# Router masks from unscaled logits, two tiles of them ahead of the last output matmuls, and a new order at the end of attention

## The chip, the cores and the metric

The kernel is one program on 1 core of a Trainium2 chip. The core has engines that run side by side and wait for each other through semaphores: TensorE (PE, matmuls and transposes), VectorE (DVE), ScalarE (ACT), GpSimd (POOL), and SyncE (SP), which here only issues DMAs. The metric is the device time of one execution in microseconds (us); lower is better. The median of three runs is 588.94 us (588.57 to 591.16).

## The reference

One decoder layer over 512 tokens of width 1024, all in float32. Cut to what matters:

```python
xn = rms_norm(h, g_mix);  u_a, v_a, q_b, k_b, v_b = split(xn @ w_in)
y_a = rms_norm(mixer_a(u_a, v_a, ...), g_out_a)      # gated mixing in chunks of 128 tokens
y_b = rms_norm(mixer_b(q_b, k_b, v_b, ...), g_out_b) # attention, 8 heads of 64
h   = h + concatenate([y_a, y_b]) @ w_out
hn  = rms_norm(h, g_ffn)
g_prob = softmax(hn @ w_group);  g_sel = top 1 of 4 groups
e_prob = softmax(the 8 expert logits of that group);  top 2 of them, weights normed to sum 1
h   = h + sum over the 2 chosen experts of weight * (silu(hn @ w_gate) * (hn @ w_up)) @ w_down
h   = h + (p @ w_ple) * sigmoid(rms_norm(h, g_ple) @ w_ple_gate)
```

There are 32 experts in 4 groups of 8. Each has a gate, an up and a down matrix of 1 MB each, so the experts' weights are 96 MB.

## The kernel before, in words

The 512 tokens are 4 tiles of 128 (`NT = 4`). Each stage goes over the tiles. There is no scheduler: every engine has its own instruction list, written by hand, and runs it strictly in that order. What an engine waits for is a semaphore count (`wait_ge`).

**Input projection and attention.** Matmuls of float32 data are made as three matmuls of an upper and a lower part of both sides (`hi`, `lo`). ACT writes the upper parts, DVE subtracts to get the lower parts. Attention runs in 16 steps (`STEPS`, variable `s`), one for each pair of heads and tile. In a step PE makes the scores of step s+1, some filler work, the transposes of the probabilities (`turned(s)`), and the product with the values of step s-1 (`values(s - 1)`); DVE scales the probabilities (`scale_probs`, L1252 and L1255) and takes the row maximum of the next step (`row_max`, L1246); ACT makes the exponentials (`exps`, L1002) and copies the turned probabilities (`turned_probs`, L1012). The filler of steps 11 to 14 is mixer A: `mixing` on PE (L680), `mixed` on DVE (L1260), the transposes of its rows (`turned_y_a`, L688), their upper part on ACT (`rows_of_y_a`, L1032) and their lower part on DVE (`lower_tile`, L1273). The lower part of `w_out` (`lower_out`, L1279, eight rows k of it) also lies on DVE in these steps. `y_a_rows` (L703) are the first output matmuls, of tile 0's y_a part.

**Output projection.** Unit n = 2t + half is tile t, columns 0 to 511 or 512 to 1023. Each unit has a y_a part (w = 0) and a y_b part (w = 1), each of 12 matmuls (L779) in a PSUM bank of its own; the semaphore `wo_done` counts parts, so 16 in all. The row norms of y_a and y_b are applied when DVE adds the parts to `h` (L1334, L1337). Squares for these norms come from ACT (L1069 for y_a; L1028 for y_b, then 16 matmuls with a column of ones, L740). Before tile 1 starts, PE transposes the first tile of `p` (L797), which needs the DMA of `p` (L423). While PE works on tile t it also transposes `h` of tile t-1 (L753) and multiplies by the router's weights (`logits`, L764).

**Routing.** For each tile DVE computes 1/rms of the rows (`rsqrt`, a chain of 12 small instructions), scales the logits by it (L1325, L1326), and scales the rows themselves (`scaled_rows`, L1172), which go to DRAM (`hn_rows`). After the last tile DVE makes 0/1 masks of the group and of the two best experts (`one_hot_of_max`, L1356 to L1373), PE turns these into ranks (L825, L828), DVE into positions and one-hot matrices (L1381 to L1409), PE into lists of rows for each round (L837), DVE into indices (`gidx` for gathers, `sidx` for scatters). POOL then gathers the rows from `hn_rows` by `gidx` (L516).

**Experts.** The experts' weights lie in a ring of 6 slots (3 pairs) in SBUF that takes the room of x, w_in, w_out and y_a, y_b. Each round treats 32 rows for each expert of a pair: DVE copies the gathered rows (L1434), PE transposes (L848) and multiplies by gate and up (L861), then by down (L875). There are 28 rounds in the profile. When the last round of a pair has made its gate and up products, SP refills the pair (`refill`, L374 to L380). The first fill of the ring waits until the memory is free; the part that the change touches is

```python
            sp.wait_ge(wo_done, 4 * NT)
            load_gate(0)
            load_down(0)
            load_static(1)
```

## Time and profile before

| | us |
|---|---|
| median of 3 runs | 588.94 (588.57 to 591.16) |
| the profiled execution | 586.44, its span 584.7 |
| PE busy | 492.8 (84% of the span) |
| DVE, ACT, POOL busy | 241.8, 191.4, 76.9 |
| DMA packets' time on the main queue | 56.4% of 16 engines' span |
| mean granted TensorE clock | 0.944 |

The span runs from the first to the last instruction; the time of an execution is 1.74 us more. Busy shares are means over stages with different limits: up to about 250 us the kernel projects and attends, from about 250 to 290 us it routes and fills the ring, and then the experts' rounds run until about 515 us. In the rows below a time at the start of a row is us from the start of the span; "x64" is a count of instructions; what stands in brackets is the idle time of the engine just before the row and what ended it.

### The profile page before, as it was taken

The page shows a single profiled execution, that of the slowest core. Times are in us where ns is not written, and L with a number is a line of the kernel's source. Part 1 is how long each engine was busy: PE and PEld are TensorE (multiplying, and loading weights), DVE is VectorE, ACT ScalarE, POOL GpSimd, SP SyncE. Part 2 cuts the span into 40 slices and gives each one's busy share as a digit, 9 for nine tenths or more (in the row PEclk, how much of TensorE's full clock was granted, in tenths as well). Part 3 has the DMA queues.
Part 4 walks back from the last instruction along what each step waited for, and adds up shares of the span by engine and source line. Part 5 has one row for each costly group of instructions (what it writes and reads, how often), then busy time and mean ns, then how long its engine had stood idle before and what let it go on. Part 6 is the DMA issues. An engine that isn't in the chain of part 4 may idle for free. (4 is left out here: it accounts for less than half of the span.)

```text
span 584.7 us, 10509 instructions
## 1 busy us (share of the span) xinstructions
PE 492.8 (84%) x3941; PEld 331.1 (57%) x3942; DVE 241.8 (41%) x585; ACT 191.4 (33%) x378; POOL 76.9 (13%) x136
## 2 busy tenths in 40 slices
PE   6999999999876989987688889889876548838896
PEld 6888877777535868853244445445432224417685
DVE  4389562579564255466111111111110001155972
ACT  5464348869773211113111111111110001156220
POOL 2000000000000000001133333333331103310000
PEclk9999999999987889989799999999997779969999
DMA  8530312030440340069999999999999999957001
GB/s 327 152 135 10 144 35 111 22 123 2 183 177 0 127 162 36 37 283 410 356 408 423 424 424 424 371 416 410 361 421 425 427 423 424 389 207 296 36 37 72
DMA packets 39656, 141.02 MB, mean 241 GB/s; under 512 B 8880, under 2 KB 9904, under 8 KB 31440
## 3 DMA queue, kind: packets, MB, share of 16 engines
q1 hardware_dynamic: 34544, 131.77, 56.4%
q0 software_dynamic: 4800, 8.41, 3.8%
q10 hardware_dynamic: 288, 0.53, 0.2%
...
## 5 line engine op out<-in xcount | busy, mean ns | idle before, releaser
L861 PE MATMUL ps<-mem 128*32 128x256 f32 x1792 | 110.4, 401 | 27.9 <-DMA mem<-in_w_up_e 21.6
L861 PEld LDWEIGHTS ps<-mem 128*32 128x32 f32 x1792 | 65.1, 116 | 82.0 <-issue 33.4
L1449 DVE TENSOR_TENSOR mem<-mem,ps 128x128 f32<-128x128 f32 x28 | 8.1, 288 | 192.8 <-ACT mem L1103 192.8
L875 PE MATMUL ps<-mem 128*32 128x512 f32 x448 | 53.9, 596 | 12.8 <-ACT mem L1105 11.9
L596 PE MATMUL ps<-hi,hi 128*128 128x512 f32 x160 | 64.3, 402 | 0.0
L596 PE MATMUL ps<-hi,lo 128*128 128x512 f32 x160 | 62.6, 391 | 0.0
L596 PE MATMUL ps<-lo,hi 128*128 128x512 f32 x160 | 62.3, 390 | 0.0
L1103 ACT ACTIVATE mem<-ps 128x128 f32<-128x128 f32 x28 | 7.8, 278 | 119.6 <-PE ps L861 119.6
L1108 ACT ACTIVATE mem<-ps 128x512 f32 x28 | 16.7, 597 | 63.3 <-PE ps L875 63.3
L516 POOL DMA_INDIRECT mem<-hn_rows,gidx x4 | 4.2, 1046 | 240.5 <-DMA hn_rows<-mem 233.0
L596 PEld LDWEIGHTS ps<-hi,hi 128*128 128x128 f32 x160 | 30.1, 188 | 6.7 <-DVE lo L1181 1.1
L596 PEld LDWEIGHTS ps<-hi,lo 128*128 128x128 f32 x160 | 30.0, 188 | 6.5
L596 PEld LDWEIGHTS ps<-lo,hi 128*128 128x128 f32 x160 | 30.1, 188 | 5.7
L1190 DVE SCALAR_TENSOR_TENSOR lo<-raw,g,hi 128x512 fp32r<-128x512 f32 x40 | 27.1, 746 | 13.3 <-ACT hi L949 13.1
L516 POOL DMA_INDIRECT mem<-hn_rows,gcol x28 | 29.4, 1051 | 24.0 <-POOL gcol L532 24.0
L875 PEld LDWEIGHTS ps<-mem 128*32 128x32 f32 x448 | 13.9, 108 | 32.8 <-issue 31.5
L543 POOL DMA_INDIRECT y_rows<-mem,scol x28 | 28.9, 1031 | 24.4 <-POOL scol L540 15.7
L922 PE MATMUL ps<-wpg_hi,hi 128*128 128x512 f32 x64 | 25.4, 397 | 3.4 <-DVE hp_lo L1481 3.4
L974 ACT ACTIVATE mem<-ps,rs 128x512 f32<-128x512 f32 x20 | 13.7, 686 | 40.2 <-PE ps L596 37.6
L949 ACT ACTIVATE hi<-raw,g 128x512 fp32r<-128x512 f32 x40 | 25.3, 713 | 0.0
L923 PE MATMUL ps<-wpg_lo,hi 128*128 128x512 f32 x64 | 25.0, 390 | 0.0
L924 PE MATMUL ps<-wpg_hi,hp_lo 128*128 128x512 f32 x64 | 25.0, 390 | 0.0
...
## 6 DMA issues: line engine op xcount, KB each, us to landing
...
mem<-in_w_down_e SPq DMA_DIRECT2D x12, 512.0 KB, 10.3
...
```

The lines of the kernel that those rows point to most:

```text
L516: pool.indirect_dma_start(out=xg[:, 512 * b:512 * b + 512], out_offset=None, in_=hn_half, in_offset=bass.IndirectOffsetOnAxis(ap=col, axis=0),
L543: pool.indirect_dma_start(out=y_half, out_offset=bass.IndirectOffsetOnAxis(ap=scol[:, b:b + 1], axis=0), in_=ya[:, 512 * b:512 * b + 512], ...
L596: last = mm(ps[4 + m % 2][:, :], a[:, k, t * P:t * P + P], b[:, n % 2, k], start=(k == 0 and a is x_hi and b is win_hi), stop=(k == KD - 1 ...
L861: last = mm(ps[0][64 * c + BLK * s:64 * c + BLK * s + BLK, 0:256], xgT[:, k % 4, at:at + BLK], two[s][:, 0:2, k * FF + c * P:k * FF + c * ...
L875: last = mm(ps[2][64 * half + BLK * s:64 * half + BLK * s + BLK, :], aT[:, 64 * c + BLK * s:64 * c + BLK * s + BLK], two[s][:, 2, c * D + ...
L922: mm(ps[n % 4][:, :], hp_hi[:, t % 2, k], upper, start=(k == 0), stop=False)
L923: mm(ps[n % 4][:, :], hp_hi[:, t % 2, k], lower, start=False, stop=False)
L924: last = mm(ps[n % 4][:, :], hp_lo[:, t % 2, k], upper, start=False, stop=(k == KD - 1))
L949: e_.activation(win_hi[:, n % 2, k], win[:, n % 2, k], ACT.Copy, scale=g3[:, 0, k:k + 1])\
L974: e_.activation(chunks[c][:, t], ps[4 + m % 2][:, :], ACT.Gelu_apprx_tanh if c < 2 else ACT.Copy, scale=rs[:, 0, t:t + 1]).then_inc(proj_e ...
L1108: e_.activation(ya[:, bass.ds(r % 2 * 512, 512)], ps[2][:, :], ACT.Copy).then_inc(ya_ready_moe, 1)
L1190: v.scalar_tensor_tensor(out=win_lo[:, n % 2, k], in0=win[:, n % 2, k], scalar=g3[:, 0, k:k + 1], in1=win_hi[:, n % 2, k], op0=ALU.mult, o ...
```

## The change

- SP: of the ring's first fill six pieces (gate of expert 0, 1, 2, 4, up of 4, down of 0) wait for `wo_done` 14 and not 16.
- The router's weights are loaded with row j * 128 + p on partition p, in pieces of 16 and 128 bytes; a second copy of `g_ffn` is loaded in that order (`gk`). The transposes of `h` for the router then read 128 neighbouring columns.
- PE: the first mixing matmul needs one eviction less (`proj_ev`). `y_a_rows(0)` stands behind `turned(14)` and `values(13)`. The matmuls with ones are 4, of squares summed over j by DVE (`sum_of_squares`), and stand inside the first y_b part. In the last tile both y_a parts come first, and the transposes of the last rows come in two halves. The product of p and `w_ple` (L814, eight parts) uses four banks in place of two, and its fifth part stands behind the matmuls of L837. The first pair's rounds have a loop of their own.
- ACT: the upper parts of y_a's rows are made ahead of `turned_probs`; the squares of y_a in steps 14 and 15; the last tile's squares in two halves; it also scales and stores the last tile's rows.
- DVE: lower parts of y_a's rows ahead of the rest of steps 13 and 14, four rows of `w_out`'s lower part one step later; logits are copied unscaled, and `masks(0, 2)` runs before the last tile's updates, `masks(2, 4)` after them. The scale is applied to the differences that go into the exponentials. Of the two index lists `sidx` comes first, and `gidx` is `sidx` with its upper bits masked off; POOL's gathers wait for `gidx` alone.

The core of the diff:

```diff
+                     (gk[:, :], g_ffn[0].rearrange("(k p) -> p k", p=P)),
+                     (wr[:, :, 0:NG], w_group[0].rearrange("(k p) n -> p k n", p=P)),
+                     (wr[:, :, NG:], w_expert[0].rearrange("(k p) n -> p k n", p=P))]
...
+            sp.wait_ge(wo_done, 4 * NT - 2)
+            load_gate(0)
+            load_gate(1)
+            load_down(0)
+            load_gate(4)
+            load_up(4)
+            load_gate(2)
             sp.wait_ge(wo_done, 4 * NT)
-            load_gate(0)
...
-            pool.wait_ge(idx_ready, 1)
+            pool.wait_ge(gidx_ready, 1)
...
+            pool.wait_ge(idx_ready, 1)
...
-                    pe.wait_ge(proj_ev, 5 * NT)
+                if g < 2:
+                    pe.wait_ge(proj_ev, 5 * NT - 1 + g)
...
-                if s == 14:
-                    pe.wait_ge(exp_done, 2 * s + 2)
-                    y_a_rows(0)
                 turned(s)
                 if s:
                     values(s - 1)
+                if s == 14:
+                    y_a_rows(0)
...
-                pe.wait_ge(ysq_ready, 4)
+                pe.wait_ge(ysum_ready, 3)
                 for t in range(NT):
-                    for j in range(4):
-                        last = mm(ps[6][:, t:t + 1], ysq[:, j, t * P:t * P + P], ones1[:, :],
-                                  start=(j == 0), stop=(j == 3))
+                    last = mm(ps[6][:, t:t + 1], ysq[:, 0, t * P:t * P + P], ones1[:, :], start=True, stop=True)
...
+            def turned_h(t, parts=(0, 1)):
+
+                for part in parts:
+                    pe.wait_ge(h_ready, 2 * NT - 1 + part if t == NT - 1 else 2 * t + 2)
+                    if t:
+                        pe.wait_ge((hta_ready, htb_ready)[part], t)
+                    for j in range(4 * part, 4 * part + 4):
...
+            def output_part(n, w, ks):
...
+            pe.wait_ge(yblo_ready, 4)
+            output_part(0, 1, (4, 5, 6))
+            squares_of_y_b()
+            output_part(0, 1, (7,))
+            output_part(1, 1, (4, 5, 6, 7))
+            transposes_of_p(0)
...
+                pe.wait_ge(h_ready, n - 1)
+                output_part(n, 0, (0, 1, 2, 3))
+                turned_h(t - 1)
+                output_part(n, 1, (4, 5, 6, 7))
+                logits(t - 1)
+                pe.wait_ge(h_ready, n)
+                output_part(n + 1, 0, (0, 1, 2, 3))
+                output_part(n + 1, 1, (4, 5, 6, 7))
...
+            pe.wait_ge(h_ready, n - 1)
+            output_part(n, 0, (0, 1, 2, 3))
+            turned_h(NT - 2)
+            pe.wait_ge(h_ready, n)
+            output_part(n + 1, 0, (0, 1, 2, 3))
+            logits(NT - 2)
+            output_part(n, 1, (4, 5, 6, 7))
+            output_part(n + 1, 1, (4, 5))
+            turned_h(NT - 1, (0,))
+            output_part(n + 1, 1, (6, 7))
+            turned_h(NT - 1, (1,))
+            transposes_of_p(NT - 1)
...
-                if n >= 2:
-                    pe.wait_ge(pw_ready, n - 1)
+                if n >= 4:
+                    pe.wait_ge(pw_ready, n - 3)
...
-            embedding(4)
...
+            embedding(4)
...
+            first_rounds = pe.value_load(regs[0:1, 0:1], min_val=1, max_val=S // BLK)
             transposes_of_rows(0)
+            with pe.Fori(0, first_rounds) as k:
+                expert_round(k, 0, 1)
...
+                if s in (13, 14):
+                    rows_of_y_a(2 * (s - 13))
+                    rows_of_y_a(2 * (s - 13) + 1)
                 turned_probs(s)
...
-                if s in (13, 14):
-                    rows_of_y_a(2 * (s - 13))
-                    rows_of_y_a(2 * (s - 13) + 1)
+                if s >= 14:
+                    squares_of_y_a(2 * (s - 14))
+                    squares_of_y_a(2 * (s - 14) + 1)
...
+            squares_of_h(NT - 1, slice(0, 512), ssh[:, 0:1], NT)
+            upper_h(NT - 1)
+            act_e.wait_ge(h_ready, 2 * NT)
+            squares_of_h(NT - 1, slice(512, D), ssh[:, 1:2], NT + 1)
+            act_e.wait_ge(htb_done, NT)
+            e_.activation(hT[:, (NT - 1) % 2, 4:8], ps[5][:, :].rearrange("p (k t) -> p k t", k=4), ACT.Copy)\
+                .then_inc(htb_ready, 1)
+            turned_p(NT - 1)
+            act_e.wait_ge(rsh_ready, 1)
...
+            e_.activation(xs[:, 1].rearrange("p (k a) -> p a k", k=KD), h[:, NT - 1].rearrange("p (a k) -> p a k", k=KD),
+                          ACT.Copy, scale=rs[:, 1, NT - 1:NT]).then_inc(xs3_ready, 1)
+            act_e.wait_ge(xs3_ready, 1)
+            act_e.dma_start(hn_dram[(NT - 1) * P:NT * P], xs[:, 1]).then_inc(st_hn[1], 16)
...
+                v.tensor_tensor(ysq[:, 0], ysq[:, 0], ysq[:, j], ALU.add).then_inc(ysum_ready, 1)
...
+                if s in (13, 14):
+                    lower_tile(2 * (s - 13))
+                    lower_tile(2 * (s - 13) + 1)
                 if s % NT == 1 and s > 4:
                     lower_rows(s // NT - 1)
+                if s in (11, 15):
+                    sum_of_squares((s - 7) // 4)
                 if 6 <= s < 10:
                     lower_out(s - 6)
                 if s in (11, 12):
...
-                if s in (12, 13):
-                    lower_out(2 * (s - 12) + 4)
-                    lower_out(2 * (s - 12) + 5)
                 if s in (13, 14):
-                    lower_tile(2 * (s - 13))
-                    lower_tile(2 * (s - 13) + 1)
+                    lower_out(2 * (s - 13) + 4)
+                    lower_out(2 * (s - 13) + 5)
             lower_rows(3)
+            sum_of_squares(3)
...
-                v.tensor_scalar(lge[:, t], ps[6][:, at + NG:at + NG + E], rs[:, 1, t:t + 1], None, ALU.mult)
...
+                v.tensor_copy(lge[:, t], ps[6][:, at + NG:at + NG + E])
...
+            def masks(a, b):
...
+            n = 2 * NT - 2
+            link(update(n, 0, 2 * n + 1))
+            lower_h(NT - 2)
+            dve.wait_ge(sb_read, 1)
+            link(masks(0, 2))
+            link(update(n + 1, 0, 2 * n + 2))
+            raw_logits(NT - 2)
+            update(n, 1, 2 * n + 3).then_inc(h_ready, 1)
+            update(n + 1, 1, 2 * n + 4).then_inc(h_ready, 1)
+            dve.wait_ge(sq_done[1], NT + 1)
+            link(v.tensor_tensor(ss3[:, 1, NT - 1:NT], ssh[:, 0:1], ssh[:, 1:2], ALU.add))
+            rsqrt(rs[:, 1, NT - 1:NT], ss3[:, 1, NT - 1:NT], D, 1)
+            dve.sem_inc(rsh_ready, 1)
+            raw_logits(NT - 1)
+            masks(2, NT).then_inc(mb_ready, 1)
...
-            scaled_rows(NT - 1)
+            dve.wait_ge(pp_done, NT)
+            dve.wait_ge(st_hn[0], 32)
...
+            v.tensor_tensor(ratio[:, :], ratio[:, :], rs[:, 1], ALU.mult).then_inc(ex_in, 1)
...
-            v.tensor_scalar(sidx[:, :], ps[6][:, 0:NCOL], none_half[:, :], None, ALU.add).then_inc(idx_ready, 1)
+            link(v.tensor_scalar(sidx[:, :], ps[6][:, 0:NCOL], none_half[:, :], None, ALU.add))
+            v.tensor_scalar(gidx[:, :], sidx[:, :], int(NONE) + 2 * S - 1, None, ALU.bitwise_and).then_inc(gidx_ready, 1)
+            dve.sem_inc(idx_ready, 1)
```

The order on each engine before and after, at three places. In the names a number behind a tile is its buffer.

DVE before, from the end of step 12 to the start of step 14 (`lo8` is `w_out`'s lower part, `lo4` that of y_a's rows, `nmx` the row maximum, `rrec` the scale of the probabilities):

```order
L1260 SCALAR_TENSOR_TENSOR mem_50<-ps5,bs_74,mem_50 128x4x128 [waits mix_done]
L1279 SCALAR_TENSOR_TENSOR lo8_54<-raw8_55,goab_73,hi8_53 128x1024 [waits wohi_ready] x2
L1252 RECIPROCAL rrec_85<-rsum_84 128x2 [waits exp_done]
L1255 TENSOR_SCALAR mem_50<-mem_50,rrec_85 128x256 [waits dve_step]
L1255 TENSOR_SCALAR mem_50<-mem_50,rrec_85 128x256
L1246 TENSOR_REDUCE nmx_83<-ps1 128x1 [waits s_done]
L1246 TENSOR_REDUCE nmx_83<-ps2 128x1 [waits s_done]
L1266 TENSOR_TENSOR yb_lo_57<-mem_50,yb_hi_56 128x512 [waits ybhi_ready]
L1279 SCALAR_TENSOR_TENSOR lo8_54<-raw8_55,goab_73,hi8_53 128x1024 [waits wohi_ready] x2
L1273 TENSOR_TENSOR lo4_52<-ps4,hi4_51 128x4x128 [waits yahi_ready]
L1273 TENSOR_TENSOR lo4_52<-ps5,hi4_51 128x4x128 [waits yahi_ready]
L1252 RECIPROCAL rrec_85<-rsum_84 128x2 [waits exp_done]
```

DVE after, the same stretch:

```order
L1320 SCALAR_TENSOR_TENSOR mem_50<-ps5,bs_74,mem_50 128x4x128 [waits mix_done]
L1312 RECIPROCAL rrec_85<-rsum_84 128x2 [waits exp_done]
L1315 TENSOR_SCALAR mem_50<-mem_50,rrec_85 128x256 [waits dve_step]
L1315 TENSOR_SCALAR mem_50<-mem_50,rrec_85 128x256
L1306 TENSOR_REDUCE nmx_83<-ps1 128x1 [waits s_done]
L1306 TENSOR_REDUCE nmx_83<-ps2 128x1 [waits s_done]
L1340 TENSOR_TENSOR lo4_52<-ps4,hi4_51 128x4x128 [waits yahi_ready]
L1340 TENSOR_TENSOR lo4_52<-ps5,hi4_51 128x4x128 [waits yahi_ready]
L1326 TENSOR_TENSOR yb_lo_57<-mem_50,yb_hi_56 128x512 [waits ybhi_ready]
L1346 SCALAR_TENSOR_TENSOR lo8_54<-raw8_55,goab_73,hi8_53 128x1024 [waits wohi_ready] x2
L1312 RECIPROCAL rrec_85<-rsum_84 128x2 [waits exp_done]
```

The first pair of `lower_out` is gone from step 12, and one pair is left ahead of step 14's scale; the lower parts of y_a's rows stand right behind the row maximum. The second pair now stands in step 14 in the same way, ahead of step 15's scale.

PE before, at the end of attention (`hi8` and `lo8` are `w_out`; `ps2` is the bank of tile 0's y_a part, `ps6` and `ps7` take the turned probabilities, `ps3` the values):

```order
L688 MATMUL ps5<-ident_65,mem_50 128x128 [waits yalo_ready,ya_ready]
L688 MATMUL ps5<-ident_65,mem_50 128x128 x3
L703 MATMUL ps2<-hi8_53,hi4_51 128x512 [waits wolo_ready,yalo_ready,exp_done]
...
L703 MATMUL ps2<-hi8_53,lo4_52 128x512
L655 MATMUL ps6<-ident_65,mem_50 128x128 [waits pt_ready,p_ready]
L655 MATMUL ps6<-ident_65,mem_50 128x128 x2
L655 MATMUL ps7<-ident_65,mem_50 128x128 [waits pt_ready,p_ready]
```

PE after, the same place:

```order
L704 MATMUL ps5<-ident_65,mem_50 128x128 [waits yalo_ready,ya_ready]
L704 MATMUL ps5<-ident_65,mem_50 128x128 x3
L670 MATMUL ps6<-ident_65,mem_50 128x128 [waits pt_ready,p_ready]
L670 MATMUL ps6<-ident_65,mem_50 128x128 x2
L670 MATMUL ps7<-ident_65,mem_50 128x128 [waits pt_ready,p_ready]
L670 MATMUL ps7<-ident_65,mem_50 128x128 x2
L682 MATMUL ps3<-mem_50 64x128 [waits pt_ready]
L682 MATMUL ps3<-mem_50 64x128 x3
L719 MATMUL ps2<-hi8_53,hi4_51 128x512 [waits wolo_ready,yalo_ready]
```

The 12 matmuls of `y_a_rows(0)` no longer stand in front of `turned(14)`; they stand between `values(13)` and `turned(15)`.

DVE before, in the last tile (`ps0` to `ps3` are the four output parts, `ps5` the turned rows, `lge` and `lgg` the logits):

```order
L1334 SCALAR_TENSOR_TENSOR h_49<-ps0,rsab_81,h_49 128x512 [waits wo_done]
L1337 SCALAR_TENSOR_TENSOR h_49<-ps1,rsab_81,h_49 128x512 [waits wo_done,dve_step]
L1320 COPY mem_50<-ps5 128x512 [waits ht_done]
L1334 SCALAR_TENSOR_TENSOR h_49<-ps2,rsab_81,h_49 128x512 [waits wo_done]
L1337 SCALAR_TENSOR_TENSOR h_49<-ps3,rsab_81,h_49 128x512 [waits wo_done,dve_step]
```

DVE after, the same place (`Mb` is the sum of the two masks):

```order
L1426 SCALAR_TENSOR_TENSOR h_49<-ps0,rsab_81,h_49 128x512 [waits wo_done]
L1390 COPY mem_50<-ps5 128x512 [waits htb_done,dve_step]
L1400 TENSOR_REDUCE mem_50<-lgg_91 128x2 [waits sb_read]
...
L1418 TENSOR_TENSOR Mb_93<-mem_50 128x64 [waits dve_step]
L1426 SCALAR_TENSOR_TENSOR h_49<-ps2,rsab_81,h_49 128x512 [waits wo_done,dve_step]
L1395 COPY lge_92<-ps6 128x32 [waits lg_done,dve_step]
L1396 COPY lgg_91<-ps6 128x4
L1426 SCALAR_TENSOR_TENSOR h_49<-ps1,rsab_81,h_49 128x512 [waits wo_done,dve_step]
L1426 SCALAR_TENSOR_TENSOR h_49<-ps3,rsab_81,h_49 128x512 [waits wo_done]
```

The 19 instructions of `masks(0, 2)`, of which the first and last are shown, now precede the y_a update of unit 7.

## Rows read from the trace of the kernel before

**Rows 1.** Windows: us; busy time of the engines; granted clock; DMA share; GB/s.

```profile
289.00:290.00 1.00, 0.88 (x12) 0.42 (x4) 0.29 (x1) 0.28 (x1) 0.00 (x0) 1.00 0.30 121
450.00:500.00 50.00, 32.99 (x397) 15.61 (x400) 5.73 (x14) 5.49 (x14) 11.22 (x19) 0.86 1.02 424
```

**Rows 2.** Timeline, first rounds: start, us, engine, line, operation, tiles, count, idle before.

```profile
280.83 0.43 DVE L1434 COPY mem<-mem 128x512 f32<-128x512 f32 x1 [7.34 <-POOLq L523]
...
283.72 5.57 PE L861 MATMUL ps<-mem 128*32 128x256 f32 x64 [1.23 <-DVE mem L1439]
...
293.17 3.66 PE L861 MATMUL ps<-mem 128*32 128x256 f32 x64 [0.44 <-issue]
```

**Rows 3.** Timeline of SP's queue: last tile's loads and the first refill.

```profile
251.61 0.33 SPq L354 DMA_DIRECT2D mem<-in_w_gate_e  x1
...
289.53 0.41 SPq L374 DMA_DIRECT2D mem<-in_w_gate_e  x1
```

**Rows 4.** Timeline of DVE in steps 12 to 15 of attention.

```profile
166.63 2.48 DVE L1279 SCALAR_TENSOR_TENSOR lo<-raw,goab,hi 128x1024 fp32r<-128x1024 f32 x2 [0.87 <-ACT hi L1039]
...
169.75 1.02 DVE L1246 TENSOR_REDUCE nmx<-ps 128x1 f32<-128x384 f32 x2
...
177.30 0.15 DVE L1252 RECIPROCAL rrec<-rsum 128x2 f32<-128x2 f32 x1
...
186.54 0.15 DVE L1252 RECIPROCAL rrec<-rsum 128x2 f32<-128x2 f32 x1
```

**Rows 5.** Timeline of PE, steps 11 to 15 of attention.

```profile
157.03 2.86 PE L680 MATMUL ps<-mem,pT 128*128 128x512 f32 x4 [1.96 <-ACT mem L974]
...
176.93 1.94 PE L688 MATMUL ps<-ident,mem 128*128 128x128 f32 x8 [3.77 <-DVE lo L1273]
...
192.23 1.09 PE L667 MATMUL ps<-mem 128*64 128x128 f32 x16
```

**Rows 6.** Timeline of PE from tile 0 to tile 1.

```profile
197.60 3.63 PE L740 MATMUL ps<-ones,mem 128*128 128x1 f32 x32
...
208.04 0.44 PE L797 MATMUL ps<-ident,mem 128*128 128x128 f32 x2 [2.49 <-DMA mem<-in_p]
```

**Rows 7.** Timeline of SP's queue, the load of p.

```profile
199.61 0.47 SPq L423 DMA_DIRECT2D mem<-in_p  x1
```

**Rows 8.** DMA issues: KB each, median us from issue to landing.

```profile
mem<-in_p SPq DMA_DIRECT2D x1, 512.0 KB, 8.4
...
mem<-in_w_s SPq DMA_DIRECT2D x1, 256.0 KB, 13.7
...
wr<-in_w_expert SPq DMA_DIRECT2D x1, 128.0 KB, 3.0
mem<-hn_rows,gidx POOLq DMA_INDIRECT x4, 7.1
```

**Rows 9.** Timeline of PE, the last tile.

```profile
237.63 0.48 PE L779 MATMUL ps<-hi,hi 128*128 128x512 f32 x1
...
246.87 1.87 PE L764 MATMUL ps<-wr,mem 128*128 128x36 f32 x16
```

**Rows 10.** Timeline of DVE, routing.

```profile
257.07 0.17 DVE L1356 TENSOR_REDUCE mem<-lgg 128x4 f32<-128x16 f32 x1
...
262.41 0.29 DVE L1373 TENSOR_TENSOR Mb<-mem 128x128 bf16<-128x128 f32 x1
...
264.30 0.18 DVE L1381 TENSOR_SCALAR mem<-ps 128x32 int32<-128x32 f32 x1
...
272.33 0.27 DVE L1421 TENSOR_SCALAR sidx<-ps,none_half 128x52 uint32<-128x52 f32 x1
```

**Rows 11.** Timeline of POOL, the first gather.

```profile
273.66 1.19 POOL L516 DMA_INDIRECT mem<-hn_rows,gidx  x1 [233.01 <-DMA hn_rows<-mem]
```

**Rows 12.** Timeline of SP's queue and of PE at the start.

```profile
22.54 0.67 SPq L405 DMA_DIRECT2D wr<-in_w_expert  x1
...
36.70 0.60 PE L611 MATMUL ps<-ident,mem 128*128 128x128 f32 x4
```

240 lines of the change are left out of this document (117 added, 123 removed).

## The prediction

> **What bounds the kernel now.** I read the windows first. In the experts' stage the DMA share is 1.02 at 424 GB/s over 50 us, while PE is busy 33 of 50 [rows 1]. So from the first refill on the end is set by the weights' stream, and what counts is when that stream gets going for good. The timeline shows a hole just before it: from 289 to 290 the share is 0.30 [rows 1], the ring being full, and the first refill is issued at 289.53 [rows 3], when the first round's gate and up products (283.72 plus 5.57 = 289.29, [rows 2]) are done. The ring's first fill starts at 251.61 [rows 3] and is through before 289, so it isn't late. The chain to follow is therefore: end of attention, four tiles of output, routing, first gather, first round. Each us taken from it moves the refill, the stream behind it and the end by one us, as long as the ring's fill stays ahead. The profiled execution took 586.44 (span 584.7 plus 1.74); I work against that and carry the difference over to the median of 588.94.
>
> **Part A, the end of attention: 5.0 us.** Three edits act. (1) In step 11 PE stood idle 1.96 before the mixing matmuls, for ACT's eviction [rows 5]. The first one no longer needs that eviction. Its half of the 2.86 of the two (1.4) can go ahead; I take 1.3. (2) The first pair of `lower_out` (2.48, at 166.63) leaves DVE's list ahead of step 13's row maximum at 169.75 [rows 4]. (3) The lower parts of y_a's rows stand directly behind the row maximum, so PE's wait of 3.77 at 176.93 [rows 5] goes. What is late next is step 14's scale: the same pair of 2.48 now stands ahead of it. With 1.3 + 2.48, less some 0.5 for the exponentials that DVE then waits for, it comes at 174.0 in place of 177.30 [rows 4], and PE is idle until then, as before. From there to step 15's scale took 9.24 (177.30 to 186.54, [rows 4]), with the 12 matmuls of `y_a_rows(0)` on PE in the way of `turned(14)`. Now that way is free, but DVE has a list of its own: the scale (1.0), the row maximum (1.2), waiting for exponentials and upper parts (about 1.5), lower parts (1.3) and the second pair (2.48), about 7.5 together by the rows of the same kinds and my reading of the chain. So step 15's scale comes at 181.5, 5.0 early. PE's last three matmuls of `y_a_rows(0)` wait for the same pair and end 1 us later, as `turned(15)` becomes possible. The last values ended at 193.32 (192.23 plus 1.09, [rows 5]) and now end at 188.3. Bounds: 2.0, if each moved pair costs the chain its full length once more; 6.5, if PE also keeps its full clock where it now runs at half. The squares of y_a on ACT lie behind `turned_probs` of steps 14 and 15, while ACT waits for PE; uncovered they would cost up to 2.4 once.
>
> **Part B, from the last values to tile 1: 4.9 us.** PE waited 2.49 for p before its transposes at 208.04 [rows 6]. p was issued at 199.61 [rows 7], 6.3 after the last values, because SP also waits for the squares of y_a, which stood behind the last values. It landed 8.4 later [rows 8]. With those squares done in steps 14 and 15, SP's wait ends with the last values, and p is its fourth issue: three ahead at 0.47 each [rows 7] are 1.4. It lands 9.8 after the last values in place of 14.7: 4.9 saved. The cover for the rest: PE has 30 matmuls in between, at 0.235 each (36 of them with 8 transposes in the 9.24 from 237.63 to 246.87, [rows 9]), and the products with ones, a quarter of 3.63 [rows 6], or 0.9: 8.0 in all, under 9.8. So the 2.7 saved on the products with ones gives nothing by itself; p stays the last. DVE's sums (three additions) end about 3 after the last values, before PE comes to the ones; the norms and updates on DVE, behind the ones, are ready 9 after the last values, just in time for p. Bounds: 3.0 if one of these is later than I think, 6.5 if PE's clock, at half in part of tile 1 before, doesn't fall after the shorter wait.
>
> **The ring's first fill: nothing by itself.** Six pieces now wait for 14 parts. The two y_a parts come first in the last tile, about 6.6 after its start. The tile starts 9.9 earlier than 237.63, so the fill starts near 234.3, 17.3 before 251.61. But the refill waits for the first round, not for the fill: the hole at 289 grows. It counts only in that the queue is nearly empty when the gathers come (part D).
>
> **Part C, routing: 1.8 us.** From the last tile's start the masks began at 19.4 (257.07) and the chain behind the ranks at 26.7 (264.30, [rows 10]). Up to the last logits little is won: 0.1 to 0.2, since halved squares and a copy that goes to ACT stand against four transposes in the way. Then 19 instructions for two tiles. In the rows an instruction of 16 columns takes 0.21 from start to start, one of 128 columns 0.32; the 14 wide ones have now 64 columns, which I put between, at 0.265: 4.7 in place of 5.7, so 1.0. From the masks' end (262.70) to 264.30 was 1.6 with the rows' scaling, which goes to ACT; six small ones take 1.25: 0.35. Of the index lists POOL needs two instructions where it waited for three: 0.3 of the time between 272.33 [rows 10] and its start at 273.66 [rows 11]. The other wait that ended there, the store of the last rows, leaves some 6 us sooner relative to the tile. `masks(0, 2)` itself (4.7) stands between two updates of the last tile; PE has its y_a part of unit 7 and the logits to do there (4.5), and the next update has until 11 after the tile's start, so it is covered; if it weren't, it would cost up to 2. Bounds of the part: 0.5 and 2.5.
>
> **Part D, gather and first round: 0.5 us.** The gather took 7.1 to land in a full queue [rows 8]; the nearest row in a quiet one is 3.0 (the router's weights, [rows 8]). By then the fill has two or three pieces left. I take 0.5 from the bounds 0 and 4.1. The first round ran 5.57, where a later one takes 3.66 [rows 2]; PE still idles ahead of it, so I keep 5.57. Its own loop adds code and takes a register load out of the way: between 0.5 lost and 1.9 won, and I take 0. The product of p and `w_ple` is through about 5 us before the gather lands.
>
> **Sum.** 5.0 + 4.9 + 1.8 + 0.5 = 12.2. The profiled execution becomes 574.2, the median 576.7.
>
> **Where the router's weights are loaded.** They land at 25.5 (22.54 plus 3.0, [rows 8, 12]) and are first waited for at 36.70 [rows 12]: 11.2 to spare. The new form moves them in 2048 pieces of 16 and 128 bytes, plus 1024 of 4 bytes. By the row of the router's weights, three loads of 3.0 cost nothing. By the row of `w_s`, 512 pieces in 13.7 [rows 8], though behind other loads, six such would take 82 and come 71 late. I take the nearer row. The Trainium skill, "DMA: Bandwidth & Descriptors", section Specifications, asks for 512 bytes or more in a transfer for full rate, since smaller ones are a read-modify-write. By that rule these three loads get slower, which speaks against the change; no row here shows pieces of 16 bytes by themselves.
>
> **Rivals.**
> (1) *Attention's end gives nothing*: DVE has the same work in steps 12 to 15, and both moved pairs stand ahead of a scale that PE waits for. For it speaks that DVE's list is full there; against it, the 3.77 and the 9.24 that had other causes. Then 7.2 remain: 581.7.
> (2) *More than I count*: the clock stays up in tile 1 (1.6), the gather lands in an empty queue (3), attention gives 1 more: 571.1.
> (3) *The earlier fill gets in the way of the gathers and stores, or the experts' stage isn't moved by its start*: the gain is eaten, 588.9. Against it: the fill that is left then is shorter than before, and the share of 1.02 [rows 1].
> (4) *Slower*: the small pieces. From 23.4 us for the three loads (11.2 + 12.2) the kernel is slower than before. At half of what `w_s`'s row gives, 41 us, projection waits 30 and the time is 606.5.
>
> **How the numbers follow.** Forecast (570.5 to 580) 0.66; rival 1 0.18; rival 2 0.08; rival 3 0.05; rival 4 0.03. About 0.5% is what a measurement of this kernel tells from no change. Faster by over 0.5%: 0.66 + 0.18 + 0.08 = 0.92; within: rival 3 with some of the others' tails taken as balanced, 0.05; slower 0.03. The range runs from 570.5, rival 2's side, to 583.5, past rival 1.
>
> **What would show it.** In the changed profile: last values near 188; p's transposes about 10 after them with PE idle 1 to 2 before; the fill's first issue near 234; the masks' end 1.5 to 2 sooner relative to the last tile; POOL's first gather near 262; the first refill near 277; a hole in the DMA of over 5 us before it; then shares of 1.0 to the end. Wrong would be a first refill later than 284, a stall at the first use of the router's weights, or a refill that moves while the end doesn't.

## The result, and the profile after

The changed kernel took 569.45 us (median of 567.96, 568.84, 570.06 and 572.45), the kernel before, run beside it, 588.83 us. The ratio is 0.966 (95% interval 0.962 to 0.971). Run again beside three of the experiments it took 565.93 us (564.57 to 567.39, five executions), at a ratio of 0.963 (0.961 to 0.965). So the change brings 19.4 us in the first comparison and 21.5 in the second. The forecast was 12.2 us and 576.7, and the fast end of its range was 570.5: the gain was put too small.

First the head of the page of the changed kernel's first profiled execution (time 572.45, the slowest of its four), with PE's row of busy tenths left out.

```profile
span 570.7 us, 10495 instructions
PE 488.2 (86%) x3917; PEld 326.2 (57%) x3918; DVE 244.9 (43%) x607; ACT 193.8 (34%) x382; POOL 76.7 (13%) x136
...
PEclk9999999999997899988999999999988789869899
DMA  8631404040270700898899999998999999766001
```

The windows of the same execution (us; busy time of the engines; granted clock; DMA share; GB/s) answer to [rows 1]:

```profile
270.00:272.00 2.00, 2.00 (x44) 1.04 (x32) 0.00 (x0) 0.00 (x0) 0.59 (x1) 1.00 0.24 53
272.00:274.00 2.00, 1.41 (x13) 0.74 (x13) 1.27 (x3) 0.56 (x2) 0.07 (x1) 1.00 0.38 86
434.00:484.00 50.00, 33.63 (x400) 15.64 (x396) 5.08 (x12) 5.21 (x13) 11.25 (x20) 0.86 1.02 424
```

The experts' stage runs on the weights' stream as before (1.02, 424 GB/s). The hole ahead of the first refill is there, wider than before: the share is 0.24 and 0.38 over 4 us, where before it was 0.30 over the one from 289 to 290. So the frame of the prediction held: what counts is when the first refill is issued. The milestones, with the kernel before from [rows 2 to 11], and two profiled executions of the changed kernel (the second took 565.93):

| us | before | changed, 1st | changed, 2nd | earlier by, forecast | earlier by, measured |
|---|---|---|---|---|---|
| last values end | 193.32 | 184.57 | 184.57 | 5.0 | 8.75 / 8.75 |
| transposes of p, tile 0 | 208.04 | 194.67 | 193.48 | 9.9 | 13.37 / 14.56 |
| transposes of p, tile 2 | 237.50 | 223.99 | 221.41 | 9.9 | 13.51 / 16.09 |
| first gather on POOL | 273.66 | 258.47 | 255.72 | 11.7 | 15.19 / 17.94 |
| first refill | 289.53 | 272.44 | 269.84 | 12.2 | 17.09 / 19.69 |
| span | 584.7 | 570.7 | 564.2 | 12.2 | 14.0 / 20.5 |

The timeline of PE in the changed kernel, 1st execution (start, us, line, operation, tiles, count, idle before), shows where most of it comes from; [rows 5, 6] are the rows before:

```profile
172.70 1.54 PE L670 MATMUL ps<-ident,mem 128*128 128x128 f32 x6 [3.16 <-DVE mem L1315]
...
179.31 0.50 PE L719 MATMUL ps<-hi,hi 128*128 128x512 f32 x1 [0.24 <-DVE lo L1346]
...
180.12 1.04 PE L670 MATMUL ps<-ident,mem 128*128 128x128 f32 x8
...
183.48 1.09 PE L682 MATMUL ps<-mem 128*64 128x128 f32 x16
```

Step 14's transposes are at 172.70, step 15's at 180.12 (187.27 before), the last values at 183.48. Between 180 and 186 the granted clock is 1.00; in the same stretch of the kernel before, 187 to 193, it is 0.72, so PE ran part of the way at 1.2 GHz and not at 2.4. The next rows are PE ahead of tile 0, the two executions one behind the other, and then the ranks, the first gather and the first round:

```profile
194.67 0.44 PE L799 MATMUL ps<-ident,mem 128*128 128x128 f32 x2 [1.92 <-DMA mem<-in_p]
...
248.75 0.19 PE L853 MATMUL ps<-Mb,earlier 128*128 128x32 bf16 x1 [0.30 <-DVE Mb L1418]
...
258.47 1.19 POOL L530 DMA_INDIRECT mem<-hn_rows,gidx  x1 [217.90 <-DVE gidx L1509]
...
265.50 0.43 DVE L1523 COPY mem<-mem 128x512 f32<-128x512 f32 x1 [7.04 <-POOLq L537]
267.12 0.65 PE L876 MATMUL ps<-ident,mem 128*128 128x128 f32 x4 [1.64 <-ACT mem L1147]
268.55 3.66 PE L889 MATMUL ps<-mem 128*32 128x256 f32 x64 [0.78 <-DVE mem L1528]
```

```profile
193.48 0.44 PE L799 MATMUL ps<-ident,mem 128*128 128x128 f32 x2 [0.73 <-DMA mem<-in_p]
...
207.55 0.38 PE L799 MATMUL ps<-ident,mem 128*128 128x128 f32 x2
```

In the two executions the scales of steps 14 and 15, the transposes and the last values stand at the same times up to 184.57. Only the first y_a rows at 176 to 178 differ (0.63 each in the first, 0.40 in the second), and they end ahead of a wait for DVE. Then p lands 1.2 us sooner in the second, and tile 0's transposes to tile 1's take 14.07 instead of 15.48: after the idle 1.92 the clock fell to 1.2 GHz for part of the tile (window 194:198: 0.64), after 0.73 it didn't (193:197: 1.00). The rest of their distance lies behind the refill: the last round's gate and up products took 5.35 in the first execution, and 3.66 in the second, and its last stage fell to the lower clock once more (window 529:534: 0.66; the same products in the second, 524:529: 1.00). That is why the profiled pair gives 14.0 and the medians 19.4.

### The profile page after: what moved, and what is told of

It reads as the page before. It is cut to its first block and busy times, and to the rows that moved or that the text cites. A ratio compares the mean times of both kernels' runs of the same rounds, so it can differ in the third digit from the quotient of the medians.

```text
span 570.7 us, 10495 instructions
## 1 busy us (share of the span) xinstructions
PE 488.2 (86%) x3917; PEld 326.2 (57%) x3918; DVE 244.9 (43%) x607; ACT 193.8 (34%) x382; POOL 76.7 (13%) x136
## 6 DMA issues: line engine op xcount, KB each, us to landing
mem<-in_w_up_e SPq DMA_DIRECT2D x6, 1024.0 KB, 11.7
```

## The experiments

Each was timed beside the kernel before; "ratio" is to it, with the 95% interval. Experiments 5 to 8 were timed side by side. Where experiments 11 to 16 are set against experiment 5, the medians come from different sessions, and the traces carry the argument. Each experiment has one trace. The expectations stand as they were written ahead of the runs.

**1. The mixing wait alone** (in the kernel before):

```diff
-                    pe.wait_ge(proj_ev, 5 * NT)
+                if g < 2:
+                    pe.wait_ge(proj_ev, 5 * NT - 1 + g)
```

> The kernel before with one edit: PE's first mixing matmul waits for one eviction less (the wait for the last eviction is now held by DVE's first product of mixer A, which reads what it writes). In the changed kernel the scores of step 13 came 2.3 us earlier than before, where the prediction took 1.3 for this edit. Clock theory: PE's shorter idle keeps its granted clock at full in steps 11 and 12, so the transposes of step 11 take 1.04 in place of 1.85 and the scores of step 13 start near 160.0 (162.27 before). Wait theory (the prediction's): only the mixing matmul is brought forward, the clock falls all the same, and the scores start near 161.0. Either way the last values move by at most the same amount and the time by 1 to 2.3 us (586.5 to 588).

586.27 us, ratio 0.999 (0.997 to 1.002). Scores of step 13 came at 159.70 instead of 162.27, the last values ended at 190.58 instead of 193.32: 2.7 earlier, twice the term of 1.3. But the end didn't move. Two rows tell where it went (of before, [rows 2] has the round; the products of p and `w_ple` took 5.39 there):

```profile
262.84 7.08 PE L815 MATMUL ps<-mem,pT 128*128 128x512 f32 x12 [2.19 <-ACT mem L1096]
269.36 1.37 PE L838 MATMUL ps<-ohb,ohs 128*128 128x52 f32 x8
...
282.32 6.48 PE L862 MATMUL ps<-mem 128*32 128x256 f32 x64 [1.69 <-DVE mem L1442]
```

After an idle stretch the three products of p and `w_ple` that stand ahead of the index products ran at 1.2 GHz and held these up by 1.7, and the first round, at 1.2 GHz throughout, took 0.9 more than in the profile of before. The first refill was issued 0.5 earlier (289.04).

**2. All of attention's order** (mixing wait, PE's, ACT's and DVE's order in steps 12 to 15; in the kernel before):

```diff
-                if s == 14:
-                    pe.wait_ge(exp_done, 2 * s + 2)
-                    y_a_rows(0)
                 turned(s)
                 if s:
                     values(s - 1)
+                if s == 14:
+                    y_a_rows(0)
```

> The kernel before with all edits to the order in attention's steps 11 to 15 (mixing wait, upper and lower parts of y_a's rows first, lower_out one step later, y_a_rows(0) behind values(13)), and nothing else. If the whole of part A lies in these, the last values end near 184.6 as in the changed kernel (193.32 before), 8.7 early, and since p is still issued behind the squares of y_a, tile 1 starts 8.7 early and the first refill comes near 280.8; time 580. Rival: part of the 8.7 is from the squares of y_a moved on ACT; then the last values end near 187 or 188 and the time is about 583.

579.21 us, ratio 0.988 (0.984 to 0.991). Last values at 184.26, 9.06 earlier than before, where the whole change has 8.75. So what part A missed lies within these edits. The three products of p and `w_ple` ahead of the index products took 7.08 here too, as in experiment 1; the first refill came at 280.58.

**3. The squares of y_a in steps 14 and 15 alone** (in the kernel before):

```diff
+                if s >= 14:
+                    squares_of_y_a(2 * (s - 14))
+                    squares_of_y_a(2 * (s - 14) + 1)
```

> The kernel before with only the squares of y_a moved into steps 14 and 15 on ACT, so that SP issues the load of p right behind the last values. The prediction's part B says that p lands 4.9 earlier, but here PE still makes 16 products with ones, and it was busy until 205.5: only its idle 2.49 can go. So tile 1 starts 2.5 early and the time is about 586.3. If the clock also stays up in tile 1 (1.6 us at half clock before), 4.1 early, 584.7. Rival: updates of h on DVE take over as the last wait and only 1 to 1.5 is saved.

584.04 us, ratio 0.996 (0.993 to 0.998). p was issued at 193.94 instead of 199.61 (the last values themselves ended 0.74 earlier in this trace). PE didn't wait for it any more: with the sixteen products with ones it was itself the last, at 204.85, and tile 1 came 13.92 later instead of 15.55. The last tile was 4.85 early. Of that, 2.4 were lost to the lower clock ahead of the index products (7.99 for the three products), and the first round took 6.49.

**4. Experiments 2 and 3 together:**

> Both of the last two together. Expected by adding: last values near 184.6, tile 1 near 197.0 (8.7 + 2.5 = 11.2 early), first refill near 278.3, time about 577.6. The changed kernel starts tile 1 at 194.9, 13.4 early, so the missing 2.1 would be the products with ones (2.7 less there). If instead tile 1 starts at 195 here already, the products with ones are worth nothing, as the prediction said.

578.78 us, ratio 0.985 (0.980 to 0.989). Transposes of p at 198.44 with no idle time. The last values moved 8.7, tile 1 11.3 (212.33 from 223.59), the first gather only 8.6: the three products ahead of the index products took 8.17 here. The changed kernel has the transposes of p at 194.67 and 193.48, so its products with ones are worth something there; experiment 8 takes them out again.

**5. The changed kernel again:**

> The changed kernel once more, unaltered, beside the three that follow, so that they are compared with it on the same chip. Both theories: between 567 and 571 us, and the ratio to the kernel before near 0.967. If it is nearer to 0.976 (some 573 us), the step between the two profiled spans (584.7 to 570.7) is the change's true size and the first medians flattered it; if it is at 0.967, single executions scatter by more than the rest of the difference.

565.93 us, ratio 0.963 (0.961 to 0.965). Below the lower end of what I had written (567). This is the second execution of the table above.

**6. The changed kernel, first fill of the ring late:**

```diff
-            sp.wait_ge(wo_done, 4 * NT - 2)
+            sp.wait_ge(wo_done, 4 * NT)
```

> The changed kernel, with the whole first fill of the ring waiting for the last product of the last tile, as before; it is then issued from 239.7 us instead of 230.8, 8.9 us later. Theory 1 (the prediction's step): the fill gives nothing by itself, as the first round waits for the gathered rows and the refills for the first round; time as the changed kernel's within 0.5 us, first refill issued near 272.4. Theory 2: the transfers of the fill are one unbroken stream that ends near 268 in the changed kernel and has only some 3.5 us of air behind it (0.75 us in 265:268 and 2.8 in 270:274), so the same bytes end 8.5 later, the refills queue behind them, and everything from the rounds on is about 5.0 us later: 574.5 us, no hole near 272 in the DMA share, and the first round still at 268.5 or a little later.

568.42 us, ratio 0.968 (0.966 to 0.970): 2.5 more than in experiment 5, between the two theories. The first refill was 1.8 later (271.65), and the rows of PE show why:

```profile
263.42 0.91 PE L875 MATMUL ps<-ident,mem 128*128 128x128 f32 x4 [2.17 <-DVE mem L1522]
265.11 6.29 PE L888 MATMUL ps<-mem 128*32 128x256 f32 x64 [0.78 <-DVE mem L1527]
```

The round began 0.8 earlier and ran at 1.2 GHz, 6.29 instead of 3.66: the 1.8 is the clock's. PE's products of p and `w_ple` ended 1.6 earlier than in experiment 5 (261.2, 262.8), so PE stood idle 2.17 for the gathered rows; that this comes from the late fill isn't shown. There was no hole in the DMA's share any more (0.96 to 1.08 from 262 to 280), and a further 0.8 came on until the y rows. So the earlier fill isn't worth the 5.0 of theory 2, and this one run can't part its share from the clock's: between 0.8 and 2.6.

**7. The changed kernel, masks of four tiles at the end:**

```diff
-            link(masks(0, 2))
...
-            masks(2, NT).then_inc(mb_ready, 1)
+            masks(0, NT).then_inc(mb_ready, 1)
```

> The changed kernel, with the masks of all four tiles made at once behind the last logits instead of two tiles of them during the last output tile. Theory 1 (the prediction's step): the masks then take 5.5 to 5.7 us on DVE instead of 4.57, so ranks, index products, gather, first round and first refill come 1.0 us later (first gather 259.5, first refill 273.4), and the time is 1.0 higher. Theory 2: the time does not follow, since the stream of transfers is what is late there: first refill 1.0 later but no change of the time beyond 0.3.

569.29 us (565.34 to 572.9), ratio 0.970 (0.967 to 0.974). The masks were indeed 1.0 longer, but the transposes of p behind the last tile came 1.1 sooner:

```profile
236.83 0.38 PE L799 MATMUL ps<-ident,mem 128*128 128x128 f32 x2
...
245.58 0.19 PE L853 MATMUL ps<-Mb,earlier 128*128 128x32 bf16 x1 [2.96 <-DVE Mb L1418]
```

From the transposes of p of tile 2 (221.00) to the ranks it is 24.58; in experiment 5 (221.41 to 246.12) 24.71. So the early masks gain nothing as they stand: they hold up the updates of the last tile by what they save. The medians are 3.4 apart, which the trace of this run (span 563.6, shorter than experiment 5's) doesn't explain. Its six executions (565.34 to 572.90, at mean granted clocks of 0.952 to 0.958) cover the range of the changed kernel's nine (564.57 to 572.45, at 0.952 to 0.970), so the clock is likely in it; whether the order of the masks has a part in that is open.

**8. The changed kernel, sixteen products with ones:**

```diff
-                    last = mm(ps[6][:, t:t + 1], ysq[:, 0, t * P:t * P + P], ones1[:, :], start=True, stop=True)
+                    for j in range(4):
+                        last = mm(ps[6][:, t:t + 1], ysq[:, j, t * P:t * P + P], ones1[:, :],
+                                  start=(j == 0), stop=(j == 3))
```

> The changed kernel, with the squares of y_b summed by sixteen products with ones on PE again, and the three sums on DVE left out. Theory 1 (the prediction's step): the shorter products give nothing by themselves, because p is the last thing that tile 1 waits for: transposes of p at 194.7 as now, idle time before them gone, time unchanged. Theory 2: PE, with its products, is what ends last: transposes of p near 198.4 as in the kernel with both orders of attention changed, 3.8 later, of which tile 1 gives back some 1.6 since the clock no longer falls; from tile 2 on 2.2 us later, time 2.2 higher.

572.37 us, ratio 0.974 (0.972 to 0.976): 6.4 above experiment 5. Theory 2, and more than it:

```profile
188.40 3.63 PE L755 MATMUL ps<-ones,mem 128*128 128x1 f32 x32
191.89 0.50 PE L788 MATMUL ps<-hi,yb_hi 128*128 128x512 f32 x1
192.21 0.61 PE L788 MATMUL ps<-lo,yb_hi 128*128 128x512 f32 x1
192.62 0.63 PE L788 MATMUL ps<-hi,yb_lo 128*128 128x512 f32 x1
...
197.01 0.38 PE L801 MATMUL ps<-ident,mem 128*128 128x128 f32 x2
```

Behind the one-column products the wide ones take 0.63 instead of 0.39 (granted clock 0.57 from 192 to 196), and tile 1's work begins 3.5 later than in experiment 5; the first gather is 3.65 later. The traced span is 5.6 longer: 2.9 of it have come by the y rows, and 2.7 lie behind them (67.4 to the end instead of 64.7), where the clock fell once more in this execution (530:535: 0.66). So the edit is shown to cost the 3.65 up to the gather; the rest of the 6.4 may be chance. The kernel before has the same fall behind the same products (202:206: 0.57).

**9. PE kept busy at the end of attention** (kernel before; `busy` waits for the copies of an earlier step and transposes the identity n times):

```diff
+                    if s == 14:
+                        busy(28, 18)
...
+                if s == 15:
+                    busy(30, 22)
```

> The kernel before, with 40 transposes of the identity, which nothing reads, in two idle stretches of PE: 18 ahead of turned_y_a(2) in step 14, 22 ahead of the transposes of step 15. Nothing else moves; only PE's granted clock can change. Theory 1 (the clock is the missing part of the step on attention's end): from 173 us on PE runs at 2.4 GHz instead of 1.2 in 172:181 and 187:193; the first y_a rows take 2.8 us instead of 4.4 but end in idle time, the second ones and the products between take some 1.4 less, and the last values end near 191.9 instead of 193.3, the first refill is near 288.1. Theory 2 (the clock is not what those products wait for): last values at 193.3 within 0.3, time as before.

583.37 us, ratio 0.992 (0.989 to 0.995).

```profile
173.20 2.82 PE L711 MATMUL ps<-ident 128*128 128x128 f32 x18
176.86 1.23 PE L688 MATMUL ps<-ident,mem 128*128 128x128 f32 x8 [0.84 <-DVE lo L1282]
...
180.70 0.82 PE L655 MATMUL ps<-ident,mem 128*128 128x128 f32 x6
...
185.07 1.09 PE L655 MATMUL ps<-ident,mem 128*128 128x128 f32 x8 [0.30 <-DVE mem L1264]
...
188.49 1.09 PE L667 MATMUL ps<-mem 128*64 128x128 f32 x16
```

Forty transposes that nothing reads make the kernel 4.4 us faster. The last values ended at 189.58: 3.7 earlier, not 1.4. I had put the first y_a rows in idle time; they weren't. Step 14's transposes stood behind them (182.90 before, 180.70 here), and ACT's copies and DVE's scale of step 15 behind those. That is 2.2, and the second y_a rows give 1.5.

**10. PE kept busy ahead of the first round** (kernel before):

```diff
+            for n in range(36):
+                nc.tensor.transpose(ps[7][:, 0:P], ident[:, :], ident[:, :])
             pe.wait_ge(pw_ready, 2 * NT)
```

> The kernel before, with 36 transposes of the identity, which nothing reads, in the idle 4.5 us ahead of the transposes of the first gathered rows. Theory 1 (the first round runs at the clock that PE's idleness ahead of it leaves, and the refills follow it): the first round's gate and up products take 3.66 us instead of 5.57, the first refill is issued 1.9 us earlier, at 287.6, and the y rows and the end are 1.5 to 1.9 earlier. Theory 2 (the prediction's step, own loop or not: a faster round gives nothing, since the transfers are the bound there): the round takes 3.66, but the end moves by less than 0.5.

584.94 us, ratio 0.995 (0.992 to 0.998). The round took 3.66 instead of 5.57. From the first gather to the first refill it was 14.47 instead of 15.87, 1.4 less; the gather itself was 1.1 later, by the products ahead of the index products again (7.08), and the refill, at 289.23, only 0.3 earlier. The median fell by 2.8, so theory 1, with the size open between 1.4 and 2.8.

**11. The changed kernel, early masks in two parts**, ten instructions behind the update of the last tile's second y_a half, eight behind the next update:

```diff
-            link(masks(0, 2))
             link(update(n + 1, 0, 2 * n + 2))
+            masks(0, 2)
             raw_logits(NT - 2)
             update(n, 1, 2 * n + 3).then_inc(h_ready, 1)
+            link(rest_of_masks(0, 2))
```

> The changed kernel, with the masks of two tiles cut in two: 10 of their 18 instructions (2.3 us) behind the update of the last tile's second y_a half, the other 8 (2.3 us) behind the update that its first transposes wait for. In the run with all masks at the end those two waits of DVE are 2.55 and 2.38 us long. Theory 1 (the early masks hold up the last tile's updates by what they save later): PE's wait of 0.97 us for h goes, the transposes of p behind the last tile come 1.1 us earlier, the masks of the last two tiles still take 4.6, and the first gather and first refill are 1.0 to 1.1 earlier than in the changed kernel with the same clock in tile 1: first gather near 254.6 where it was 255.7, time 565.0. Theory 2 (the last tile's row scaling, not the masks, holds the end): first gather within 0.3 of the changed kernel's.

566.55 us, ratio 0.965 (0.961 to 0.968). From tile 2's transposes of p to the first gather: 222.12 to 255.37, 33.25, where experiment 5 has 34.31. The mechanism is shown (1.06 of the 1.1 expected). One of PE's two waits for h is gone, 0.91 of the other stays. The time doesn't show it: p landed 0.9 later in this execution, and its median is 0.6 above that of experiment 5.

**12. The changed kernel, p's load first:**

```diff
+            sp.dma_start(p_sb, p_v).then_inc(ld_p, 16)
             load_down(2)
             sp.dma_start(wple, wple_v).then_inc(ld_ple, 16)
-            sp.dma_start(p_sb, p_v).then_inc(ld_ple, 16)
```

> The changed kernel, with the load of p issued ahead of the two other transfers behind the last values, on a semaphore of its own. Theory 1 (p is what tile 1 waits for, and a longer wait also costs PE's full clock in tile 1): p lands 1.0 to 1.5 us sooner, PE doesn't idle ahead of its transposes (0.73 to 1.92 us in two executions of the changed kernel), which begin near 192.8, tile 1 takes 13.9 to 14.1 us in every execution instead of 14.1 or 15.5; time 565 and less scatter between executions than the changed kernel's (564.6 to 572.5). Theory 2 (DMA's landing does not depend on the place in the queue, the ring's slot is what is slow): transposes between 193.5 and 194.7, time 566 to 569 as the changed kernel.

567.25 us (566.34 to 568.07), ratio 0.965 (0.962 to 0.968). p lands in time, but the next wait stands right behind it:

```profile
192.59 0.38 PE L800 MATMUL ps<-ident,mem 128*128 128x128 f32 x2
193.52 0.47 PE L787 MATMUL ps<-hi,hi 128*128 128x512 f32 x1 [0.55 <-DVE h L1429]
```

DVE's update of h comes at 193.5, so tile 1's transposes are at 207.55, as in experiment 5 to the hundredth. So it buys no earlier tile, and theory 1 is wrong in that. The clock stayed up in tile 1 (192.5 to 196.5: 1.00), but it fell ahead of the first gather (252:256: 0.60), which came 0.7 later than in experiment 5. The six executions lie within 1.7 us; that the clock in tile 1 stays up in all of them isn't shown.

**13. The changed kernel, old mixing wait:**

```diff
-                if g < 2:
-                    pe.wait_ge(proj_ev, 5 * NT - 1 + g)
+                if g < 2:
+                    pe.wait_ge(proj_ev, 5 * NT)
```

> The changed kernel, with the mixing matmul of step 11 waiting for all twenty evictions again, as before. Theory 1 (the old wait made PE idle long enough to lose its full clock for the rest of steps 11 and 12): mixing at 1.2 GHz, scores of step 13 some 2.3 later (162.2), last values 2.3 to 2.7 later (187.0), first refill and end later by the same. Theory 2 (the prediction's term: half of the pair's 2.86, 1.3 us, and the order edits take up part of it): last values at most 1.3 later.

570.77 us, ratio 0.971 (0.966 to 0.976).

```profile
157.02 3.58 PE L696 MATMUL ps<-mem,pT 128*128 128x512 f32 x4 [1.96 <-ACT mem L1004]
```

Last values at 186.78, 2.2 later: theory 1. In the changed kernel these four are split: two at 154.81 for 1.08, two at 156.84 for 1.13, at a granted clock of 1.00. The first refill came 4.0 later, not 2.2: behind an idle 2.03 the first round ran at 1.2 GHz and took 6.58.

**14. The changed kernel, y_a_rows(0) ahead of step 14's transposes again:** the inverse of experiment 2's PE edit.

> The changed kernel, with PE's 12 matmuls of y_a_rows(0) ahead of the transposes of step 14 again, while the new order on ACT and DVE stays. Theory 1 (what made step 15 early is that those transposes, and ACT's copies behind them, don't wait for the 12 matmuls any more): step 14's transposes at 180 instead of 172.7, step 15's at 182.3 instead of 180.1, last values 2.2 later (186.8). Theory 2 (DVE's list alone sets step 15, as the prediction summed it to 7.5): the scale of step 15 and the transposes stay at 179.2 and 180.1 within 0.3, last values at 184.6.

570.72 us, ratio 0.973 (0.968 to 0.979). The last values came later, as theory 1 has it, and by more than its 2.2. But step 15's scale stayed where it was, as theory 2 has it:

```profile
178.14 0.79 PE L719 MATMUL ps<-hi,hi 128*128 128x512 f32 x1 [4.98 <-DVE lo L1347]
178.73 0.63 PE L719 MATMUL ps<-lo,hi 128*128 128x512 f32 x1
...
186.93 1.09 PE L682 MATMUL ps<-mem 128*64 128x128 f32 x16
```

```profile
172.06 0.16 DVE L1313 RECIPROCAL rrec<-rsum 128x2 f32<-128x2 f32 x1
...
179.20 0.16 DVE L1313 RECIPROCAL rrec<-rsum 128x2 f32<-128x2 f32 x1
```

Six of the twelve y_a rows run from 171.10 on; the other six wait 4.98 for DVE's second pair, then run at 1.2 GHz, with step 14's transposes behind them at 180.87. Last values at 188.02: 3.45 later. From step 14's scale to step 15's it is 7.14, with the y_a rows in the way as without them. So what shortened that stretch from 9.24 is ACT's and DVE's order. In the kernel before, DVE stood idle 5.90 in it for the upper parts, which ACT made at 184.70, behind its copies of step 14:

```profile
185.33 1.29 DVE L1273 TENSOR_TENSOR lo<-ps,hi 128x512 fp32r<-128x512 f32 x2 [5.90 <-ACT hi L1032]
```

PE's move pays behind step 15's scale.

**15. Three repairs** (p first, masks in two parts, 14 transposes of the identity ahead of the last product's second tile):

> The changed kernel, with p issued first, the masks of two tiles in two parts, and 14 transposes of the identity, which nothing reads, in PE's idle 2.3 us ahead of the second tile of the last product. If the three add up: first gather 1.0 earlier than in the changed kernel (254.7), first refill near 268.8, y rows near 498.5, and from the y rows to the end 64.7 in every execution instead of 64.7 or 66.4; time 564.5, with less scatter. If the stream of transfers is the bound by then: time 566 as before, with a first gather as early.

565.18 us, ratio 0.963 (0.959 to 0.966); first gather 254.84, first refill 268.96, y rows to end 64.7, as written. The time forecast with them was 564.5, the rival's 566; the median lies between.

**16. Five repairs**: besides, one product of p and `w_ple` ahead of the index products and 20 transposes of the identity ahead of the first rows'.

> The kernel of the run before, and besides one of the four products of p and w_ple ahead of the index products, and 20 transposes of the identity ahead of the first gathered rows' transposes. Theory 1 (in the changed kernel the last product of p and w_ple holds up the rows' transposes by 1.0 to 1.6, and with the idle time filled the first round keeps its 3.66): rows' transposes 7.6 behind the first gather instead of 8.8, first refill near 267.6, time 563.3. Theory 2 (the full clock is lost all the same, or the index products get later by the moved product): first refill 268.8 or later, time 564.5 or more.

564.67 us (564.20 to 565.39), ratio 0.962 (0.959 to 0.966).

```profile
261.98 0.66 PE L879 MATMUL ps<-ident,mem 128*128 128x128 f32 x4 [0.63 <-DVE mem L1538]
263.43 3.66 PE L892 MATMUL ps<-mem 128*32 128x256 f32 x64 [0.79 <-DVE mem L1543]
```

The rows' transposes come 7.5 behind the first gather instead of 8.8, the first refill at 267.32, 2.5 earlier than in experiment 5: theory 1 up to there, while its time of 563.3 was missed by 1.4. It is clearly faster than the kernel before. Its lead over the changed kernel (1.3 us by medians of two different sessions, with overlapping intervals of the ratio) isn't shown by the times; the trace shows it up to the refill, and its six executions lie within 1.2 us.

## Why the prediction fell short

**What bounds the kernel**: held. The stream behind the refills has 1.02 as before, and the hole ahead of the first refill is there, some 4 us wide where I had over 5. In experiment 5 the refill came 19.7 earlier and the span was 20.5 shorter.

**Part A (5.0, measured 8.75): the step that failed.** Three of its four terms were mis-sized, and the reason given for the fourth was wrong.
- The mixing wait: 1.3, measured 2.2 to 2.7 (experiments 1, 13). I took half the duration of the pair [rows 5], which was measured at 1.2 GHz behind an idle 1.96. The idle time fell to 0.95, and the granted clock from there on is 1.00 (154.8 to 159), where it was 0.62 (157 to 161).
- Step 14's scale: forecast 174.0, came at 172.03. Less the mixing's 2.2 that is 3.1 for the moved pair and the wait, where I had 2.0. The pair had an idle 0.87 of its own ahead of it [rows 4], in which DVE waited for ACT; it left the list with the pair, and I had not counted it.
- From step 14's scale to step 15's: 7.5 forecast, 7.14 measured; nearly right in size, but not for the reason I gave. I put the old 9.24 down to the y_a rows on PE in the way of `turned(14)`. With them back in the way it is still 7.14 (experiment 14); ACT's and DVE's order makes it short.
- From step 15's scale to the last values I kept the old 6.8; it took 5.4, since the y_a rows in it ran at 2.4 GHz. With the y_a rows ahead of `turned(14)` it takes 8.8 (experiment 14), so the move is worth 3.45 here, where I had it in the term above. My own bound of 6.5 named the clock and priced it at 1.5 for all of part A; the two terms that hang on it gave 0.9 + 1.4. In the old order, with the y_a rows on the path, clock alone is worth 3.7 (experiment 9).

The terms add up: 0.9 + 1.1 + 0.4 + 1.4 = 3.8 of excess, 2.3 of it the clock's.

**Part B (4.9, measured 4.6 and 5.8)**: right in size. p was issued 1.37 behind the last values (1.4 forecast) and was the last. But "the 2.7 saved on the products with ones gives nothing by itself; p stays the last" was wrong: without them PE ends 3.5 later than p (experiment 8). The cover that I summed, 8.0, was under 9.8 only with the short products in it; with the 2.7 it is 10.7, so my own sum spoke against the sentence. The clock in tile 1, one of rival 2's terms (1.6), came in one profiled execution of two (1.5).

**The ring's first fill, "nothing by itself"**: started at 230.78 and 228.19, 234.3 forecast. Late, it costs something between 0.8 and 2.6 (experiment 6). Not settled; the step is at least too flat, since with the larger gain elsewhere the stream has no air left if the fill is late.

**Part C (1.8, measured 1.7 and 1.9)**: the sum was right, two of its terms were not. The masks at the end are 1.0 shorter as written. But "so it is covered" failed for `masks(0, 2)`: it costs 1.1 in the last tile (experiments 7, 11). Two things made up for it. Up to the masks 0.6 was won where I had 0.1 to 0.2: from tile 2's transposes of p to the masks it is 19.57 before and, without early masks in the way, 18.97 (experiment 7). And behind the ranks it is 10.90 to the first gather before, 9.72 after, 1.2 where my two terms give 0.65. And a thing that I didn't see: with the third product of p and `w_ple` moved behind the index products these no longer wait for PE. In five of seven traced kernels with the old order (experiments 1, 2, 3, 4, 10) they did, by 1.7 to 2.8, with the products at 1.2 GHz for part of the way; the profile of before was one of the two in which they didn't.

**Part D (0.5, measured 1.9 and 1.75)**: mis-sized, and one step wrong. The gather landed as before (7.17 from POOL's start to the copy, now 7.03): nothing won by an emptier queue. The first round took 3.66, which I had kept at 5.57 because "PE still idles ahead of it": +1.9. PE was in fact busy with the product of p and `w_ple`, which I had through 5 us before the gather. It ended at 265.48, as the gather landed (265.50); behind it PE waits for ACT's eviction (until 266.11) and then loads the register for the first pair's loop, and the rows' transposes start at 267.12. That holds them up by 1.0 (1.62 from copy to transposes, 0.58 before). In return the way from the transposes to the round is 0.9 shorter (1.43, before 2.31). That isn't the clock: experiments 1 and 10 have the transposes at the full clock (0.63) and still 2.32 and 2.28. What went is the two register loads that the old order had in between, and for these I had taken 0. That they are the cause is read from the order of the code and not tested by itself. 0.1 - 1.0 + 0.9 + 1.9 = 1.9.

**The router's weights**: no stall at their first use, the scores of step 13 and all before them are not later. The three loads landed 2.2, 3.1 and 3.0 us after their issue, the last at 26.7; the two of the old form had 2.5 and 3.0, so the row that I took was the right one. The Trainium skill, "DMA: Bandwidth & Descriptors", section Specifications, asks for 512 bytes or more in a transfer for full rate. If it slows these loads, the trace has little of it: pieces of 16 and 128 bytes cost 0.6 at most in loads of 16 and 128 KB, and with 10 us to spare nothing of it reached the path.

**Rivals**: the result lies on rival 2's side (571.1), beyond it. Of its three terms the clock in tile 1 came at times, the gather's 3 didn't, and attention gave 3.75 more instead of 1. I gave it 0.08: each part had its clock term in the bounds (6.5, 6.5, 1.9) and I took the lower end for all, as if they were independent. But those terms have one cause, PE's idle stretches, of which the change removes or shortens several: of the 5.1 that parts A and D gave above the forecast, 0.9 + 1.4 + 1.9 = 4.2 are the clock's.
